# Value sums of a prompt attention: one head at a time, or two heads in turn on the two column halves of the array

## The chip, the cores and the metric

The kernel runs on one core of a Trainium2 chip. Its time is device microseconds of one launch, from the first to the last instruction and a little around them. A time stands for the median of several runs of the same program; beside it there is one profiled execution, from which all rows below come. TensorE is the matrix engine, VectorE (DVE) and ScalarE (ACT) the two engines that read its results out of PSUM, GpSimd (POOL) and SyncE (SP) issue transfers.

## The reference

One layer of a decoder works on a prompt of 1024 positions and on 8 sampled sequences. Only one part of it matters here, the stick-breaking attention over the prompt with 8 heads of 64 numbers each, in query blocks of 128 positions:

```
z = einsum('bqhd,bkhd->bhqk', qblk, k) * scale + bias
log_1m = where(visible, log_sigmoid(-z), 0)
between = cumsum(log_1m, axis=3, reverse=True) - log_1m
A = where(visible, exp(log_sigmoid(z) + between), 0)
out = einsum('bhqk,bkhd->bqhd', A, v)
```

Beside it, over the same rows, run a matrix-memory recurrence with 4 heads (mLSTM) and one output projection `concat(hm, hs) @ w_out`, whose result is scaled by a gate and added to `x`. All of this is float32. What comes after, a retrieval of experts for every token, takes most of the kernel's time and is not touched.

## The kernel before

The function `prompt_mix` is one stage of the program. The stages are blocks in which each engine has its own list of instructions; engines meet at the end of a block, and inside it they wait for each other through counters (semaphores). Every list is written by hand, in the order in which it runs.

`prompt_mix` walks over slots. A slot `g` is one query block `k` (0 to 7) and one attention head `h` (0 to 7), `g = 8 k + h`, so there are 64 slots (`SLOTS`) and a tail of eight more turns of the loop. In what follows s0 to s7 are the eight turns of a query block; "k5 s7" is the turn g = 47. The width of a slot is the visible part of the keys, `width(g) = (k + 1) * 128` columns. A head passes through the engines like this, two or three turns deep:

- TensorE, turn g: `logits(g)` makes the scores into `psZ` (L902, then a mask L903). `turn(g - 2)` transposes the weights `A` of an earlier head into `psA` (L912), which waits for ScalarE's last step on that head. `weigh(g - 3)` multiplies the turned weights `AT` with the values `V` into `psO` (L925). Then comes a piece of other work by s: mLSTM in s0 to s3 (L861 to L887), a transpose of its result in s4 (L934), and the output projection of the query block before in s5, s6 and s7 (L943: 6, 6 and 4 products of 512 columns). In s6 the next queries are turned (L850).
- VectorE, turn g: `keep_logits(g)` reads `psZ` into `zb` (L1116); `keep_turned(g - 2)` copies the part of `psA` over 512 columns (L1135, only from k4 on); a piece of mLSTM or, in s0, `rows_out`, which finishes 128 rows of the result (L1144, L1146); then `sums(g - 1)`: a running sum into `cum` (L1122) and a difference into `A` (L1126).
- ScalarE, turn g: in s3 the value sums of a whole query block go from `psO` into `hcT` (L1020), in s5 the turned mLSTM result (L1023); `keep_turned(g - 2)` copies the first 512 columns of `psA` (L999); `softplus(g)` makes four passes over the slot (L982, L983, L985, L987); `weights(g - 1)` takes the exponential of `A` (L992). In s4 it ends with `norm(k)`, thirteen small instructions (L1004 to L1008).

The value sum of a head has 64 output rows. Its stationary operand is a 128x64 piece of `V`, so a product uses one column half of the array: even heads write partitions 0 to 63 of `psO`, odd heads 64 to 127. A float32 product shows in the trace as two records, each with a load of its own; a transpose shows as one. `AT` has two buffers, and the copies into buffer `g % 2` wait for the count `av_out` of value sums done.

Of the kernel before, what the change touches and what calls it, by code (L numbers as in the profile page):

```python
# [17 lines left out]
ALU = mybir.AluOpType  # L18
ACT = mybir.ActivationFunctionType
# [7 lines left out]
P = 128  # L27
D = 1024
KD = D // P
SEQ = 1024  # L30
NT = SEQ // P
# [7 lines left out]
HS, DS = 8, 64  # L39
# [652 lines left out]


def prompt_mix(nc, io, sem, mod_d, mix_d, sq_d, x1_d, ident, cols, bm_rows, carry_all, sel_head, w_out, s_mx, s_v1, s_C, s_n, rows, s_loaded, **_):

    V1 = DM + 1
    SLOTS = NT * HS  # L700
    with ExitStack() as ctx:
        sb = lambda n, s, d=F32: ctx.enter_context(nc.sbuf_tensor(n, s, d))
        ps = lambda n, s, d=F32: ctx.enter_context(nc.psum_tensor(n, s, d))
        gate_a = sb("gate_a_rows", [P, D])
# [5 lines left out]
        V = sb("V", [P, NT, WS])  # L710
# [9 lines left out]
        den, ssq, fac = sb("den", [P, 2, HM]), sb("m_ssq", [P, HM]), sb("fac", [P, HM])  # L720
        junk = sb("junk", [P, P])
        lz, rz, zb, cum = sb("lz", [P, 2, SEQ]), sb("rz", [P, 2, SEQ]), sb("zb", [P, 2, SEQ]), sb("cum", [P, SEQ])
        A, AT = sb("A", [P, 2, SEQ]), sb("AT", [P, 2, NT, P])
        hcat, hcT = sb("hcat", [P, WM]), sb("hcT", [P, KD, P])
        xr, xy = sb("xr", [P, D]), sb("xy", [P, D])
        psZ, psA, psC = ps("psZ", [P, SEQ]), ps("psA", [P, SEQ]), ps("psC", [P, SEQ])
        psO, psE = ps("psO", [P, 512]), ps("psE", [P, 512])
        v1_of = lambda a, h: a[:, (h // 2) * 512 + (h % 2) * V1:(h // 2) * 512 + (h % 2) * V1 + V1]
# [9 lines left out]
        hs_done, t_hc, hc_done, y_out, x1_done, x1_stored = (sem(f"m_{n}") for n in ("hs_done", "t_hc", "hc_done", "y_out", "x1_done", "x1_stored"))  # L738

        z_out, z_lin, l_done, d_done, a_done, at_out, at_act, at_dve, av_out = (  # L740
            sem(f"m_{n}") for n in ("z_out", "z_lin", "l_done", "d_done", "a_done", "at_out", "at_act", "at_dve", "av_out"))
# [87 lines left out]
        def _(pe):  # L829
            banks = (psZ[:, 0:512], psZ[:, 512:1024], psA[:, 0:512], psA[:, 512:1024])  # L830
            n = 0
            for half in range(2):
                pe.wait_ge(k_in[half], 32)
                for pair in range(HS // 2):
                    if n >= 4:
                        pe.wait_ge(k_copied, n - 3)
                    for j in range(4):
                        t = half * 4 + j
# [74 lines left out]
                t.then_inc(at_out, 1)  # L913

            def weigh(g):
                k, h = divmod(g, HS)
                if g == 0:
                    pe.wait_ge(v_in, 16)
                pe.wait_ge(at_act, g + 1)
                pe.wait_ge(at_dve, g + 1)  # L920
                if h == 0 and k >= 1:
                    pe.wait_ge(hs_done, k)
                out = psO[(h % 2) * DS:(h % 2 + 1) * DS, (h // 2) * P:(h // 2 + 1) * P]
                for j in range(k + 1):
                    m = pe.matmul(out, V[:, j, h * DS:(h + 1) * DS], AT[:, g % 2, j, :], start=j == 0, stop=j == k)  # L925
                m.then_inc(av_out, 1)

            def project(k, s):
                if s == 4:
# [17 lines left out]
            queries(0)  # L947
            for g in range(SLOTS + HS):
                k, s = divmod(g, HS)
                if g < SLOTS:  # L950
                    logits(g)
                if 2 <= g < SLOTS + 2:
                    turn(g - 2)
                if 3 <= g < SLOTS + 3:
                    weigh(g - 3)
                if k < NT and s < 4:
                    mlstm(k, s)
                if k >= 1 and s >= 4:
                    project(k - 1, s)
                if s == 6 and k + 1 < NT:  # L960
                    queries(k + 1)
                if g == SLOTS - 2:
                    for h in range(HM):
                        t = pe.transpose(psE[:, h * P:(h + 1) * P], Cn[:, h, 0:DM], ident[:, :])
                    t.then_inc(c_turned, 1)

        @block.scalar
        def _(act):
            act.preload_act_table_set(EXP_LN)

            def keep_queries(k):
                act.wait_ge(t_sq, k + 1)
                act.activation(QT[:, k % 2, :, :], psE[:, :].rearrange("p (h t) -> p h t", h=HM), ACT.Copy).then_inc(c_sq, 1)

            def softplus(g):

                w = width(g)
                l, z = lz[:, g % 2, 0:w], zb[:, g % 2, 0:w]
                act.wait_ge(z_lin, g + 1)
                if g >= 2:  # L980
                    act.wait_ge(d_done, g - 1)
                act.activation(l, z, ACT.Abs)  # L982
                act.activation(rz[:, g % 2, 0:w], z, ACT.Relu)  # L983
                act.drain()
                act.activation(l, l, ACT.Exp, scale=-1.0)  # L985
                act.drain()
                act.activation(l, l, ACT.Ln, bias=1.0).then_inc(l_done, 1)  # L987

            def weights(g):
                a = A[:, g % 2, 0:width(g)]  # L990
                act.wait_ge(d_done, g + 1)
                act.activation(a, a, ACT.Exp).then_inc(a_done, 1)  # L992

            def keep_turned(g):
                n = by_act(g)
                act.wait_ge(at_out, g + 1)
                if g >= 2:
                    act.wait_ge(av_out, g - 1)
                act.activation(AT[:, g % 2, 0:n, :], psA[:, 0:n * P].rearrange("p (j t) -> p j t", t=P), ACT.Copy).then_inc(at_act, 1)  # L999

            def norm(k):
                act.wait_ge(den_done, k + 1)
                for h in range(HM):
                    act.activation(junk[:, :], num[:, h, 0:DM], ACT.Square, scale=den[:, 1, h:h + 1], accum_out=ssq[:, h:h + 1])  # L1004
                    act.drain()
                act.activation(ssq[:, :], ssq[:, :], ACT.Ln, scale=1.0 / DM, bias=EPS)
                act.drain()
                act.activation(ssq[:, :], ssq[:, :], ACT.Exp, scale=-0.5).then_inc(rs_done, 1)  # L1008

            keep_queries(0)  # L1010
            for g in range(SLOTS + HS):
                k, s = divmod(g, HS)
                if k < NT and s == 1:
                    act.wait_ge(t_qk, k + 1)
                    act.activation(qkT[:, 0:HM, :], psC[:, 0:512].rearrange("p (h t) -> p h t", h=HM), ACT.Copy).then_inc(c_qk_a, 1)
                if k >= 1 and s == 3:
                    act.wait_ge(av_out, HS * k)
                    if k >= 2:
                        act.wait_ge(y_out, k - 1)
                    act.activation(hcT[:, HM:KD, :], psO[:, :].rearrange("p (j t) -> p j t", t=P), ACT.Copy).then_inc(hs_done, 1)  # L1020
                if k >= 1 and s == 5:
                    act.wait_ge(t_hc, k)
                    act.activation(hcT[:, 0:HM, :], psC[:, 0:512].rearrange("p (j t) -> p j t", t=P), ACT.Copy).then_inc(hc_done, 1)  # L1023
                if k + 1 < NT and s == 7:
                    keep_queries(k + 1)
                if 2 <= g < SLOTS + 2:
                    keep_turned(g - 2)
                if g < SLOTS:
                    softplus(g)
                if 1 <= g <= SLOTS:  # L1030
                    weights(g - 1)
                if k < NT and s == 1:
                    act.wait_ge(w_sum, k + 1)
                    act.activation(wt[:, :, :], wt[:, :, :], ACT.Exp).then_inc(w_exp, 1)
                if k < NT and s == 4:
                    norm(k)
                if g == SLOTS - 1:
                    act.wait_ge(c_turned, 1)
                    act.activation(wt[:, :, :], psE[:, :].rearrange("p (h t) -> p h t", h=HM), ACT.Copy).then_inc(c_ready, 1)

        @block.vector
        def _(dve):
# [86 lines left out]
            def keep_turned(g):  # L1129
                n, w = by_act(g), width(g)  # L1130
                dve.wait_ge(at_out, g + 1)
                if w > n * P:
                    if g >= 2:
                        dve.wait_ge(av_out, g - 1)
                    dve.tensor_copy(AT[:, g % 2, n:w // P, :], psA[:, n * P:w].rearrange("p (j t) -> p j t", t=P))  # L1135
                    dve.drain()
                dve.sem_inc(at_dve, 1)

            def rows_out(k):
                dve.wait_ge(y_out, k + 1)  # L1140
                dve.wait_ge(xr_in, 16 * (k + 1))
                if k == 0:
                    dve.wait_ge(gate_in, 16)
                dve.tensor_tensor(xy[:, :], psC[:, :], gate_a[:, :], ALU.mult)  # L1144
                dve.drain()
                dve.tensor_tensor(xr[:, :], xy[:, :], xr[:, :], ALU.add).then_inc(x1_done, 1)  # L1146

            def count_rows():
                dve.wait_ge(table_in, 16)
# [6 lines left out]
            for g in range(SLOTS + HS + 1):  # L1156
                k, s = divmod(g, HS)
# [1411 lines left out]
```

## Time and profile before

| | |
|---|---|
| median of 3 runs | 4077.45 us (4074.0 to 4078.29) |
| profiled execution | 4072.07 us, of which span 4070.3 us |
| mean granted TensorE clock | 0.921 |
| TensorE busy with products | 86% of the span |
| VectorE, ScalarE, GpSimd busy | 68%, 22%, 39% |
| stage `prompt_mix` | from about 580 us to about 1086 us of the span |

Busy time is a sum over all stages. The stage looked at here is an eighth of the span, and in it the engines take turns at being the one that is waited for. The page's line of 40 slices shows it in slices 6 to 10 (about 102 us each).

### The profile page before, as it was taken

How to read it: one execution, taken by the hardware profiler on the slowest of the kernel's cores; microseconds unless marked ns; L12 is line 12 of the kernel's file. 1: busy time of each engine (PE TensorE's matmuls, PEld its weight loads, DVE VectorE, ACT ScalarE, POOL GpSimd, SP SyncE). 2: the span in 40 equal slices, each digit the busy share in tenths (PEclk: the TensorE clock that was granted, in tenths of full speed). 3: DMA queues.
4: the chain of work that ended last, by engine and by line, in shares of the span. 5: the costliest groups of instructions: out<-in, count | busy, mean ns of one | idle time of the engine just before them, and what ended most of it. 6: DMA issues, size and time to landing. Idle time of an engine off the chain costs nothing.

```text
span 4070.3 us, 39980 instructions
## 1 busy us (share of the span) xinstructions
PE 3492.6 (86%) x13253; PEld 1957.0 (48%) x13253; DVE 2776.0 (68%) x5292; ACT 908.0 (22%) x1917; POOL 1570.5 (39%) x1400
## 2 busy tenths in 40 slices
PE   7999958888766688895989899988998998998995
PEld 3444435555542688894444344444444444444442
DVE  1222244667441478886888888888898988987787
ACT  0111124656231035555110011101110111101110
POOL 0000000000264000000565766666666766666664
PEclk9999967899877799997999999999999999999997
DMA  8222032110264556654998999999999999999997
GB/s 301 90 88 90 33 125 74 49 42 24 70 192 118 200 197 249 242 214 153 384 340 314 378 389 373 338 356 398 383 381 360 391 388 371 350 368 402 386 385 275
DMA packets 378782, 1044.35 MB, mean 257 GB/s; under 512 B 32417, under 2 KB 115665, under 8 KB 374417
## 3 DMA queue, kind: packets, MB, share of 16 engines
q0 software_dynamic: 184336, 667.00, 43.9%
q1 hardware_dynamic: 194240, 374.80, 25.7%
q8 instruction: 107, 1.75, 0.2%
q14 instruction: 99, 0.80, 0.1%
HBM read 974.27 MB, written 67.14 MB: 256 GB/s over the span
## 4 chain that ended last, share of the span: by engine, by line
DVE 17%; DMA 15%; PE 7%; POOL 6%; DVEq 4%; issue 3%; ACT 0%; SPq 0%; ACTq 0%; POOLq 0%
DMA pick_v<-in_expert_v,ids 11%; DVE acc L2481 8%; DVE e_junk L2465 5%; PE psY L2364 4%; DVEq L2476 4%; POOL pick_u L2291 3%; DMA e_u<-in_expert_u 3%; PE psH L2351 3%; POOL pick_v L2299 2%; DVE e_away L1771 1%; DVE e_found L1774 1%; PE psU L2343 0%; DVE e_W L2430 0%; DVEq L1737 0%; DVE Y L2438 0%
## 5 line engine op out<-in xcount | busy, mean ns | idle before, releaser
L2351 PE MATMUL psH<-XT,e_uT 128*128 128x512 f32 x2048 | 968.5, 614 | 83.7 <-ACT e_uT L2388 83.7
L2364 PE MATMUL psY<-e_v,e_W 128*128 128x512 f32 x2048 | 890.9, 597 | 21.2 <-DVE e_W L2430 20.8
L2481 DVE SCALAR_TENSOR_TENSOR acc<-pick_v,pick_w,acc 128x1024 f32<-128x1024 f32 x571 | 733.6, 1285 | 247.9 <-DMA pick_v<-in_expert_v,ids 206.3
L2291 POOL DMA_INDIRECT pick_u<-in_expert_u,ids x576 | 721.5, 1253 | 390.8 <-DVE pick_dot L2465 257.5
L2299 POOL DMA_INDIRECT pick_v<-in_expert_v,ids x576 | 665.1, 1155 | 288.8 <-issue 155.7
L2465 DVE CUSTOM_DVE_ANT_0 e_junk<-pick_u,x_rows 128x1024 bf16<-128x1024 f32 x576 | 702.6, 1220 | 23.9 <-DMA pick_u<-in_expert_u,ids 12.2
L2364 PEld LDWEIGHTS psY<-e_v,e_W 128*128 128x128 f32 x2048 | 391.5, 191 | 518.0 <-issue 490.1
L2351 PEld LDWEIGHTS psH<-XT,e_uT 128*128 128x128 f32 x2048 | 381.5, 197 | 475.5 <-issue 375.3
L385 PE MATMUL ps_p<-w_in_sb,hT 128*128 128x512 f32 x1008 | 439.7, 595 | 0.0
L2388 ACT ACTIVATE e_uT<-psU 128x512 f32<-128x512 f32 x256 | 149.7, 594 | 741.6 <-PE psU L2343 741.5
L385 PEld LDWEIGHTS ps_p<-w_in_sb,hT 128*128 128x128 f32 x1008 | 190.1, 191 | 231.4 <-issue 231.2
L2343 PEld LDWEIGHTS psU<-e_ident,e_u 128*128 128x128 f32 x1024 | 133.7, 147 | 227.1 <-issue 155.5
L2392 ACT ACTIVATE pick_dot<-pick_dot 128x8 f32<-128x8 f32 x72 | 15.0, 208 | 1001.0 <-DVE pick_dot L2465 1000.8
L2343 PE MATMUL psU<-e_ident,e_u 128*128 128x128 f32 x1024 | 162.3, 283 | 80.8 <-DMA e_u<-in_expert_u 80.8
L2264 POOL DMA_DIRECT2D e_scores<-sc_d x4 | 2.4, 588 | 585.0 <-POOLq L103 585.0
L1982 PE MATMUL psG<-hot_a,hot_b 128*128 128x128 f32 x1024 | 150.8, 309 | 77.2 <-ACT hot_a L2039 77.2
L1222 POOL MEMSET s_own<- 128x512 f32 x1 | 0.5, 524 | 517.6 <-POOLq L103 517.6
L2039 ACT ACTIVATE hot_a<-hot_a,kT 128x128 f32<-128x128 f32 x512 | 156.2, 389 | 131.3 <-DVE hot_a L2118 130.8
L1982 PEld LDWEIGHTS psG<-hot_a,hot_b 128*128 128x128 f32 x1024 | 139.7, 219 | 86.6 <-ACT hot_a L2039 86.6
L1116 DVE TENSOR_SCALAR zb<-psZ,sb_bias_sb 128x128 f32<-128x128 f32 (+7 forms) x64 | 52.3, 818 | 150.0 <-PE psZ L903 148.2
L1953 PE MATMUL r_psQ<-hT_g,w_query_sb 128*128 128x128 f32 (+1 forms) x1280 | 147.4, 276 | 1.8 <-DVE hT_g L2106 1.0
L304 POOL DMA_DIRECT2D w_ada<-in_w_ada x16 | 14.5, 908 | 344.1 <-PE ps_m L356 265.3
(453 smaller groups left out, 3867.2 us busy)
## 6 DMA issues: line engine op xcount, KB each, us to landing
w_query_sb<-in_w_query SPq DMA_DIRECT2D x36, 2048.0 KB, 8.1
e_u<-in_expert_u SPq DMA_DIRECT2D x128, 512.0 KB, 8.0
e_v<-in_expert_v SPq DMA_DIRECT2D x128, 512.0 KB, 10.3
G_d<-G_stage SPq DMA_DIRECT2D x16, 2048.0 KB, 11.9
e_g<-G_d SPq DMA_DIRECT2D x32, 1024.0 KB, 25.0
w_ada<-in_w_ada POOLq DMA_DIRECT2D x16, 1024.0 KB, 10.0
w_in_sb<-in_w_in SPq DMA_DIRECT2D x7, 2048.0 KB, 19.4
pick_u<-in_expert_u,ids POOLq DMA_INDIRECT x576, 9.0
```

The costliest lines, as they stand in the source:

```text
L385: m = pe.matmul(ps_p[n % 4][:, :], hT[:, b, j, :], w_in_sb[:, j, c0:c0 + 512], start=j == 0, stop=j == KD - 1)
L1982: m = pe.matmul(psG[:, i % 2, t, :], ob[:, i % NO, t, :], oa[:, i % NO, t, :], start=True, stop=True)
L2039: m = act.activation(oa[:, i % NO, t, :], oa[:, i % NO, t, :], ACT.Copy, scale=kT[:, d % 2, 2, n * GT + t:n * GT + t + 1])
L2291: pool.indirect_dma_start(gu[:, i % NGU, :], None, io["expert_u"][0], bass.IndirectOffsetOnAxis(ids[:, q % 2, j:j + 1], 0)).then_inc(pu_in ...
L2299: pool.indirect_dma_start(gv[:, i % NGV, :], None, io["expert_v"][0], bass.IndirectOffsetOnAxis(ids[:, q % 2, j:j + 1], 0)).then_inc(pv_in ...
L2343: t = pe.transpose(psU[:, half, j * P:(j + 1) * P], u[:, a % NU, c * P:(c + 1) * P], ident[:, :])
L2351: m = pe.matmul(psH[a % 2][:, :], uT[:, a % 2, j, :], XT[:, j, :], start=j == 0, stop=j == KD - 1)
L2364: m = pe.matmul(psY[i % NY][:, :], W[:, (b * NBK + t) % NW, k * P:(k + 1) * P], v[:, t, half_cols(half)], start=t == 0, stop=t == NBK - 1)
L2388: act.activation(uT[:, a % 2, 4 * half:4 * half + 4, :], psU[:, half, :].rearrange("p (j e) -> p j e", e=P), ACT.Copy).then_inc(u_kept, 1)
L2465: dve.tensor_tensor_reduce(junk[:, :], gu[:, i % NGU, :], xg[:, :], 1.0, 0.0, ALU.mult, ALU.add, dot[:, i // PB % 2, i % PB:i % PB + 1]).t ...
L2476: dve.drain()
L2481: dve.scalar_tensor_tensor(out=sums_q, in0=gv[:, i % NGV, :], scalar=wgt[:, m % 2, o:o + 1], in1=sums_q, op0=ALU.mult, op1=ALU.add).then_i ...
```

## The change

The value sums of two heads are issued together. `weigh` now runs in even turns only, for the heads h - 1 and h, and goes over the key tiles in the outer loop and over the two heads in the inner one, so that successive products lie on the two column halves in turn. Since the even head's turned weights have to stay one turn longer, `AT` gets a third buffer; the 4 KB per partition that it takes are those of `xy`, and `rows_out` now uses `cum` instead, with one more drain of VectorE behind it. The counter `av_out` goes up by two for each pair.

```diff
-    SLOTS = NT * HS
+    SLOTS, NAT = NT * HS, 3
...
-        A, AT = sb("A", [P, 2, SEQ]), sb("AT", [P, 2, NT, P])
+        A, AT = sb("A", [P, 2, SEQ]), sb("AT", [P, NAT, NT, P])
...
-        xr, xy = sb("xr", [P, D]), sb("xy", [P, D])
+        xr = sb("xr", [P, D])
...
             def weigh(g):
+
                 k, h = divmod(g, HS)
-                if g == 0:
+                if g == 1:
                     pe.wait_ge(v_in, 16)
                 pe.wait_ge(at_act, g + 1)
                 pe.wait_ge(at_dve, g + 1)
-                if h == 0 and k >= 1:
+                if h == 1 and k >= 1:
                     pe.wait_ge(hs_done, k)
-                out = psO[(h % 2) * DS:(h % 2 + 1) * DS, (h // 2) * P:(h // 2 + 1) * P]
                 for j in range(k + 1):
-                    m = pe.matmul(out, V[:, j, h * DS:(h + 1) * DS], AT[:, g % 2, j, :], start=j == 0, stop=j == k)
-                m.then_inc(av_out, 1)
+                    for i in (h - 1, h):
+                        m = pe.matmul(psO[(i % 2) * DS:(i % 2 + 1) * DS, (i // 2) * P:(i // 2 + 1) * P], V[:, j, i * DS:(i + 1) * DS],
+                                      AT[:, (k * HS + i) % NAT, j, :], start=j == 0, stop=j == k)
+                m.then_inc(av_out, 2)
...
-                if 3 <= g < SLOTS + 3:
+                if 3 <= g < SLOTS + 3 and g % 2 == 0:
                     weigh(g - 3)
...
-                if g >= 2:
-                    act.wait_ge(av_out, g - 1)
-                act.activation(AT[:, g % 2, 0:n, :], psA[:, 0:n * P].rearrange("p (j t) -> p j t", t=P), ACT.Copy).then_inc(at_act, 1)
+                if g >= NAT:
+                    act.wait_ge(av_out, g - NAT + 1)
+                act.activation(AT[:, g % NAT, 0:n, :], psA[:, 0:n * P].rearrange("p (j t) -> p j t", t=P), ACT.Copy).then_inc(at_act, 1)
...
-                dve.tensor_tensor(xy[:, :], psC[:, :], gate_a[:, :], ALU.mult)
-                dve.drain()
-                dve.tensor_tensor(xr[:, :], xy[:, :], xr[:, :], ALU.add).then_inc(x1_done, 1)
+                dve.tensor_tensor(cum[:, :], psC[:, :], gate_a[:, :], ALU.mult)
+                dve.drain()
+                dve.tensor_tensor(xr[:, :], cum[:, :], xr[:, :], ALU.add).then_inc(x1_done, 1)
+                dve.drain()
```

The copy of `keep_turned` on VectorE changes as the one on ScalarE does. In the changed kernel the line numbers behind `weigh` are larger: L925 is L926, L934 is L936, L943 is L945.

On TensorE, in query block k7, the turns s5 to s7 stood like this before (L912 the transposes, L925 the value sums of one head, L943 the projection, L902 and L903 the scores):

```order
L912 MATMUL psA<-ident,A 128x128 x8
L925 MATMUL psO<-AT,V 64x128 x8
L943 MATMUL psC<-w_out_sb,hcT 128x512 x6
L902 MATMUL psZ<-KT,QT 128x512 x2
L903 MATMUL psZ<-hide,ident_h 128x128
L912 MATMUL psA<-ident,A 128x128 x8
L925 MATMUL psO<-AT,V 64x128 x8
L943 MATMUL psC<-w_out_sb,hcT 128x512 x6
L964 MATMUL psE<-ident,Cn 128x128 x4
L902 MATMUL psZ<-KT,QT 128x512 x2
L903 MATMUL psZ<-hide,ident_h 128x128
```

and stand like this in the changed kernel:

```order
L912 MATMUL psA<-ident,A 128x128 x8
L945 MATMUL psC<-w_out_sb,hcT 128x512 x6
L902 MATMUL psZ<-KT,QT 128x512 x2
L903 MATMUL psZ<-hide,ident_h 128x128
L912 MATMUL psA<-ident,A 128x128 x8
L926 MATMUL psO<-AT,V 64x128 x16
L945 MATMUL psC<-w_out_sb,hcT 128x512 x6
L966 MATMUL psE<-ident,Cn 128x128 x4
L902 MATMUL psZ<-KT,QT 128x512 x2
L903 MATMUL psZ<-hide,ident_h 128x128
L912 MATMUL psA<-ident,A 128x128 x8
L945 MATMUL psC<-w_out_sb,hcT 128x512 x4
```

The eight products of s5 have moved into s6; s5 and s7 have none.

The second place is the end of the stage on TensorE, behind the last scores. Before:

```order
L943 MATMUL psC<-w_out_sb,hcT 128x512 x4
L912 MATMUL psA<-ident,A 128x128 x8
L925 MATMUL psO<-AT,V 64x128 x8
L912 MATMUL psA<-ident,A 128x128 x8
L925 MATMUL psO<-AT,V 64x128 x16
L934 MATMUL psC<-ident,hcat 128x128 x4
L943 MATMUL psC<-w_out_sb,hcT 128x512 x16
```

In the changed kernel:

```order
L945 MATMUL psC<-w_out_sb,hcT 128x512 x4
L912 MATMUL psA<-ident,A 128x128 x8
L926 MATMUL psO<-AT,V 64x128 x16
L912 MATMUL psA<-ident,A 128x128 x8
L926 MATMUL psO<-AT,V 64x128 x16
L936 MATMUL psC<-ident,hcat 128x128 x4
L945 MATMUL psC<-w_out_sb,hcT 128x512 x16
```

The last sixteen products were two heads one after the other and are now the two heads in turn.

## Rows read from the trace of the kernel before

**Rows 1.** Stretches: length; busy PE, PEld, DVE, ACT, POOL; granted clock; DMA share, GB/s

```profile
580.00:1064.00 484.00, 411.45 (x1797) 258.77 (x1796) 281.06 (x489) 275.39 (x505) 0.00 (x0) 0.86 0.19 60
846.50:901.00 54.50, 46.97 (x234) 28.96 (x232) 35.75 (x56) 35.62 (x56) 0.00 (x0) 1.00 0.07 25
869.00:874.80 5.80, 3.57 (x23) 2.41 (x22) 3.56 (x7) 4.65 (x15) 0.00 (x0) 1.00 0.01 3
1013.70:1017.10 3.40, 1.33 (x9) 0.77 (x8) 2.73 (x3) 2.38 (x6) 0.00 (x0) 1.00 0.00 0
1017.10:1020.50 3.40, 3.40 (x17) 3.07 (x16) 1.99 (x6) 3.13 (x11) 0.00 (x0) 0.50 0.00 0
```

**Rows 2.** Who waited for whom, 580 to 1070 us: total, times, longest

```profile
DVE zb L1116 <- PE psZ L903: 148.2, 53, 7.0
PE psA L912 <- ACT A L992: 33.2, 23, 6.3
PE psC L861 <- DVE xr L1146: 13.5, 6, 2.4
```

**Rows 3.** Timeline of k5 s7: start, duration in us, what, idle before it

```profile
891.44 1.02 DVE L1116 TENSOR_SCALAR zb<-psZ,sb_bias_sb 128x768 f32<-128x768 f32 x1 [5.29 <-PE psZ L903]
891.99 1.52 PE L925 MATMUL psO<-AT,V 128*64 128x128 f32 x12
893.45 3.70 PE L943 MATMUL psC<-w_out_sb,hcT 128*128 128x512 f32 x8
```

**Rows 4.** Timeline, the value sums of s7, first (k1) and last (k6)

```profile
659.13 0.65 PE L925 MATMUL psO<-AT,V 128*64 128x128 f32 x4
659.72 3.70 PE L943 MATMUL psC<-w_out_sb,hcT 128*128 128x512 f32 x8
...
962.32 1.74 PE L925 MATMUL psO<-AT,V 128*64 128x128 f32 x14
964.00 3.70 PE L943 MATMUL psC<-w_out_sb,hcT 128*128 128x512 f32 x8
```

**Rows 5.** Timeline, s5 of k5, of k4 and of k7

```profile
872.53 1.53 PE L925 MATMUL psO<-AT,V 128*64 128x128 f32 x12
874.14 0.58 ACT L1023 ACTIVATE hcT<-psC 128x512 f32<-128x512 f32 x1
874.82 5.39 PE L943 MATMUL psC<-w_out_sb,hcT 128*128 128x512 f32 x12 [0.76 <-issue]
...
808.64 0.60 ACT L1023 ACTIVATE hcT<-psC 128x512 f32<-128x512 f32 x1
809.61 6.73 PE L943 MATMUL psC<-w_out_sb,hcT 128*128 128x512 f32 x12
...
1018.84 0.58 ACT L1023 ACTIVATE hcT<-psC 128x512 f32<-128x512 f32 x1
1020.97 5.42 PE L943 MATMUL psC<-w_out_sb,hcT 128*128 128x512 f32 x12
```

**Rows 6.** Timeline, k7 s1, then k3 s3

```profile
982.21 2.09 PE L925 MATMUL psO<-AT,V 128*64 128x128 f32 x14
984.61 1.13 PE L871 MATMUL psC<-Cn,qkT 128*128 128x129 f32 x8 [0.32 <-DVE qkT L1062]
...
739.45 1.16 PE L887 MATMUL psC<-vd,mx 128*128 128x129 f32 x8 [0.17 <-DVEq L1081]
```

**Rows 7.** Timeline of the stage's end

```profile
1057.05 5.44 PE L925 MATMUL psO<-AT,V 128*64 128x128 f32 x32
1062.53 0.60 ACT L1020 ACTIVATE hcT<-psO 128x512 f32<-128x512 f32 x1 [4.77 <-PE psO L925]
```

**Rows 8.** Groups by line and a timeline: products on column tiles in other stages

```profile
L1542 PE MATMUL a_psO<-past_V,s_mx 128*64 128x512 f32 x128 | 34.2, 694 | 38.7 <-DMA past_V<-in_cache_sb_v,past_rows 38.7
L1572 PE MATMUL a_psZ<-w_out_sb,a_hcT 128*64 128x512 f32 x32 | 16.6, 686 | 0.3 <-DVE a_hcT L1678 0.3
168.66 3.69 PE L356 MATMUL ps_m<-w_ada,c_cols 128*32 128x256 f32 x64
```

More of the change, by code:

```diff
@@ L1132, in keep_turned @@
                 if w > n * P:
-                    if g >= 2:
-                        dve.wait_ge(av_out, g - 1)
-                    dve.tensor_copy(AT[:, g % 2, n:w // P, :], psA[:, n * P:w].rearrange("p (j t) -> p j t", t=P))
+                    if g >= NAT:
+                        dve.wait_ge(av_out, g - NAT + 1)
+                    dve.tensor_copy(AT[:, g % NAT, n:w // P, :], psA[:, n * P:w].rearrange("p (j t) -> p j t", t=P))
                     dve.drain()
```

## The prediction

> **What bounds the kernel now.** I read the busy time of the whole stretch first, then who waited for whom, then the order of time inside single turns. In the 484 us in which the slots run, TensorE is busy for 411.45 us, VectorE for 281.06 and ScalarE for 275.39, and the mean granted clock is 0.86 [rows 1]. That looks like a stage bound by TensorE. The waits say more: VectorE stands 148.2 us for the scores of L903, but TensorE stands 33.2 us for ScalarE's exponential and 13.5 us for `rows_out` too [rows 2]. So some turns end on TensorE and others on the loop through VectorE and ScalarE, and only the first kind can gain. The order of time tells which. In k5 s7 TensorE goes from the value sums to the projection without a gap, and VectorE had waited 5.29 us for the mask ahead of them [rows 3]; with the projection in them, s6 and s7 are of this kind from k1 on. In s0 the mLSTM transposes wait for `rows_out` (the 13.5 us of rows 2), in s2 to s4 TensorE waits for ScalarE (most of the 33.2 us), in s1 for VectorE's `qkT` [rows 6]. In s5 the projection waits for ScalarE's copy into `hcT` [rows 5].
>
> **What two column halves are worth.** A head's value sum in k5 is 12 records in 1.52 us, or about 0.11 us from one record to the next [rows 3]. No row of this kernel shows 128-column products on two halves in turn, so I bound it. In the attention of the sampled sequences, L1542 alternates between the two halves with 512 columns: 128 records in 34.2 us, 0.267 us each. L1572 has the same shape on one half only: 32 in 16.6 us, 0.519 us each [rows 8]. That is a factor of 1.94. With 512 columns a load has four times as long to hide, but L356, on four column tiles with 256 columns, passes a record every 3.69 / 64 = 0.058 us, each with its load [rows 8], and two heads in turn need one every 0.11 / 2 = 0.055 us. The ends are a factor of 1 (nothing overlaps) and of 2; I take 1.9, since both rows lie there. A pair of heads then costs about one head, plus one record (0.11 us) to start and end.
>
> The Trainium skill (TensorE: Matmul & The Clock Gate, section on packing small matmuls) speaks against this: it says that a weight load overlaps running products only where the row groups differ, and the two halves here share all their rows. By that page a pair would cost as much as two heads, and the sum below would be near zero. The trace differs: L1542 has the same row groups on both halves and halves its time [rows 8].
>
> **The sum, turn by turn.** Half of the turns lose their value sum, the odd ones; the even ones keep about what they had.
>
> - s7, k1 to k6: the value sum stands alone between the transposes and the projection. From its first record to the projection's it takes 659.72 - 659.13 = 0.59 us in k1 and 964.00 - 962.32 = 1.68 us in k6 [rows 4]; four steps of 0.22 us lie between, so the six sum to 6.8 us. Twelve records at 0.109 us would be 1.31 us where k5 shows 893.45 - 891.99 = 1.46 us [rows 3], so entering or leaving the half-array form costs some 0.1 us, and in turns without a value sum that goes at the other side too: 6.8 + 0.6 = 7.4 us. What could be late next is ScalarE and VectorE, and they have 5.29 us of cover [rows 3]. In k0 s7 the turn is short and at half clock: 0.5 us. In k7 s7 the next transposes wait for ScalarE anyway: nothing.
> - s5: the value sum has been hiding the wait for `hcT`. In k5 it runs from 872.53, the copy ends at 874.14 + 0.58 = 874.72, and the projection starts at 874.82 after 0.76 us of idle [rows 5]. Without the sum the idle grows by what the sum took: nothing is gained, and so in k1, k2 and k6. In k7 the copy ends at 1019.42 but the projection starts at 1020.97 [rows 5], 1.5 us later; in k4 the same two are 809.24 and 809.61, 0.4 us, and with 0.1 us for k3 (an estimate, k4's pattern at less width) s5 gives 2.0 us.
> - s1: L871 waits for `qkT` already with 2.09 us of value sum ahead of it, 0.32 us in k7 [rows 6]. The wait takes the sum's place: nothing. s3 is the same with the mLSTM numerator in `qkT`'s place: L887 waits 0.17 us for it behind the value sum of k3 [rows 6].
> - s0, s2, s4: the pair comes later than one head did by 0.1 us, behind waits of over 1 us: nothing. s6 is bound by TensorE: 7 x 0.11 = 0.8 us lost.
> - The end: the last two heads are 32 records in 5.44 us, and ScalarE waits 4.77 us for them, with the last projection behind it [rows 7]. Half of that is 2.7 us gained.
> - The third buffer: the copy of head g waits for the value sum of head g - 3, which TensorE has issued ahead of the transposes that the copy reads. So it can't be what comes last. The extra drain in `rows_out` stands behind its signal, and VectorE has 3 us of cover in s0: nothing. The sum through `cum` adds no instruction.
>
> Together 7.4 + 0.5 + 2.0 + 2.7 - 0.8 = 11.8 us.
>
> **What the clock takes back.** TensorE is now idle for longer between its products. The granted clock is at 1.00 through 1013.7 to 1017.1, where TensorE is busy for 1.33 of 3.40 us, and at 0.50 in the 3.4 us behind [rows 1]; that is 2.4 and then 1.2 GHz. In k5 s5 TensorE is busy 3.57 of 5.80 us and the clock stays up [rows 1]. Without the 1.46 us of value sum it is busy for 2.1 of 5.8 us, 36%, which is no more than the 39% ahead of the fall. A fall there lands on the projection: in k4 its 12 records took 6.73 us, partly at half clock, where 5.39 is the full-clock time [rows 5], so 1.3 us each. I count three such new falls in s5 (k2, k5, k6) and one in the middle turns of some of k4 to k7, where it hits either slack or the scores: 3 x 1.3 + 1 = 5 us. The bounds are 0 and ten falls, 13 us.
>
> So 11.8 - 5 = 7 us, from 4072.07 us of the profiled execution to 4065 us. That execution lies 5.4 us under the median of the runs; against the median, 4077.45, the forecast is 4070.5 us. The stage ends in a barrier and everything later moves up with it.
>
> **The rivals.**
> 1. *The clock takes little.* The falls come where TensorE has slack, or the paired products keep it up. For it: from 846.5 to 901 us the clock stayed at 1.00, with TensorE busy for 46.97 of 54.5 us [rows 1]. Then -12 us: 4065.5.
> 2. *The clock takes all, slower.* Each odd turn of s1 to s5 has one to two microseconds less work, and if the granted clock falls once more in both s3 and s5 of k2 to k7, 12 falls at 1.3 us are 16 us: +4 us, 4081. It decides from nine falls on (9 x 1.3 = 11.8). Against it: at half clock TensorE's products fill its gaps, so a fall ends soon. The Trainium skill (TensorE: Matmul & The Clock Gate, the table of what matters for kernels) warns of this: idle gaps between bursts of products bring the clock down. The trace agrees in the row at 1017.1 [rows 1].
> 3. *The halves don't overlap* at 128 columns, because two loads don't fit behind 0.11 us of product. Then a pair costs two heads: s7 still gains 7.4 us, s6 loses the same sum plus 1.7 us for k7, the end gains nothing, s5 gives 2.0 and the clock may still fall: between 0 and +4 us, about 4079.
>
> **How the numbers follow.** The forecast has 0.50, its own range being -3 to -11 us; rival 1 has 0.20, rival 2 0.18, rival 3 0.07, and 0.05 is for what I don't see. A measurement of this kernel tells a change of 0.2%, 8.2 us, from none. Faster by more than that are rival 1 and a third of the forecast, 0.37; slower are the far half of rival 2 and some of the rest, 0.11; within it 0.52. The range runs from rival 1's -16.5 to +5.5 us: 4061 to 4083 us.
>
> **What the profile after would show.** L926 with about half of L925's busy time for as many records at like clock: right on overlap. s7 of k1 to k6 shorter by 0.7 to 1.8 us with the mask's waiter still waiting over 2 us. L945 of s5 starting at once after L1023 and an idle time of 2 us before it in k5 and k6 instead of 0.76. The end: 32 records in 2.7 to 3 us. The clock: more half-clock stretches between s1 and s5, and L945 of s5 over 6 us in some blocks. Wrong would be a pair that takes twice a head's time, a wait for `av_out` in the copies, or a granted clock over this stage that stays at 0.86.

## The result: slower by a quarter of a per cent

The changed kernel takes 4087.56 us (median of 19 runs, 4077.7 to 4092.05), the kernel before 4076.92 us in the same session (19 runs, 4063.56 to 4081.22). The ratio is 1.0027, 95% interval 1.002 to 1.0035: 11 us slower. The forecast was 7 us faster, with a range up to 4083 us; the time lies above it. The profiled execution took 4091.91 us with a span of 4090.2 us.

Stretch and waits of the changed kernel, as in [rows 1] and [rows 2]. Columns of the first row: length; busy PE, PEld, DVE, ACT, POOL; granted clock; DMA share and GB/s.

```profile
580.00:1064.00 484.00, 399.53 (x1752) 239.33 (x1749) 277.42 (x486) 272.56 (x501) 0.00 (x0) 0.77 0.17 57
```

```profile
DVE zb L1118 <- PE psZ L903: 165.9, 58, 6.6
ACT AT L1001 <- PE psA L912: 124.4, 56, 6.3
...
PE psA L912 <- ACT A L994: 23.9, 15, 6.5
```

The mean granted clock of TensorE fell from 0.86 to 0.77. VectorE waits longer for the scores than before, 165.9 against 148.2 us, although TensorE has less to do.

The overlap came as forecast. The group of the value sums in the changed kernel, and then in the kernel before (both 580 to 1085 us; count, busy us, mean ns, idle us ahead):

```profile
L926 PE MATMUL psO<-AT,V 128*64 128x128 f32 x576 | 50.1, 333 | 0.9 <-DVEq L1138 0.9
```

```profile
L925 PE MATMUL psO<-AT,V 128*64 128x128 f32 x576 | 92.0, 317 | 0.0
```

576 records take 50.1 us instead of 92.0, at a lower clock. And s7 gains as forecast. Timeline of the changed kernel in k5 s7 (start, duration, what, idle before it), to be held against [rows 3]:

```profile
902.14 0.82 PE L912 MATMUL psA<-ident,A 128*128 128x128 f32 x6
902.34 1.02 DVE L1118 TENSOR_SCALAR zb<-psZ,sb_bias_sb 128x768 f32<-128x768 f32 x1 [5.29 <-PE psZ L903]
902.80 3.60 PE L945 MATMUL psC<-w_out_sb,hcT 128*128 128x512 f32 x8
```

The projection now follows the transposes after 0.66 us. The loss is elsewhere. I measured each turn from the start of one mask record (L903) to the next, and summed them by s over k1 to k7 (s7: k1 to k6), in the profiled executions:

| us | s0 | s1 | s2 | s3 | s4 | s5 | s6 | s7 | clock |
|---|---|---|---|---|---|---|---|---|---|
| before | 61.4 | 50.7 | 45.2 | 41.2 | 42.2 | 81.2 | 63.0 | 40.8 | 0.86 |
| changed | 62.1 | 62.1 | 45.0 | 47.1 | 42.8 | 84.8 | 63.1 | 32.8 | 0.76 |

s7 gives 8.0 us, and s1, s3 and s5, the other turns without a value sum, take 11.4, 5.9 and 3.6. The last column is the mean granted clock from the first mask to the last. Each row is one execution, and s4 and s5 trade with each other: in k5 they last 6.83 and 11.58 us before and 7.94 and 10.48 us changed, 18.4 us together in both. So the 3.6 us of s5 say less than the other two. The stage as a whole, from its first to its last instruction, went from 516.1 us (567.3 to 1083.4) to 529.1 us (567.4 to 1096.5). The spans of these two executions differ by 19.9 us, so another 7 lie outside the stage; the medians, 11 us apart in all, don't confirm those.

What happens in s1 is plain in k5. First TensorE before, then the changed kernel with the VectorE rows that it waits for:

```profile
843.35 1.28 PE L912 MATMUL psA<-ident,A 128*128 128x128 f32 x5
844.55 2.20 PE L925 MATMUL psO<-AT,V 128*64 128x128 f32 x10
846.70 1.15 PE L871 MATMUL psC<-Cn,qkT 128*128 128x129 f32 x8
847.68 1.12 PE L875 MATMUL psE<-qkT 128*128 128x128 f32 x8
848.73 1.55 PE L902 MATMUL psZ<-KT,QT 64*128 64x512 f32 x4
```

```profile
851.56 1.28 PE L912 MATMUL psA<-ident,A 128*128 128x128 f32 x5
854.08 0.69 DVE L1064 COPY qkT<-psC 128x512 f32<-128x512 f32 x1
854.91 2.06 PE L871 MATMUL psC<-Cn,qkT 128*128 128x129 f32 x8 [2.07 <-DVE qkT L1064]
856.76 1.91 PE L875 MATMUL psE<-qkT 128*128 128x128 f32 x8
858.60 2.93 PE L902 MATMUL psZ<-KT,QT 64*128 64x512 f32 x4
861.46 0.29 PE L903 MATMUL psZ<-hide,ident_h 128*128 128x128 bf16 x1
```

The transposes last 1.28 us in both, and both turns begin at half clock. Before, ten records of value sum, 2.20 us of them, fill the wait for `qkT`, and what follows runs at full clock: 1.15, 1.12 and 1.55 us. In the changed kernel TensorE stands 2.07 us, L871 starts as long after the transposes (854.91 - 851.56 = 3.35 us, as 846.70 - 843.35 before), and then the same three groups take 2.06, 1.91 and 2.93 us. Their sum grows by 3.1 us, which is what the turn grows by. The granted clock of the two stretches, before and changed:

```profile
843.30:850.20 6.90, 6.90 (x37) 5.47 (x36) 6.36 (x13) 3.75 (x5) 0.00 (x0) 0.77 0.10 37
```

```profile
851.50:861.50 10.00, 7.93 (x28) 5.64 (x28) 6.44 (x13) 5.11 (x7) 0.00 (x0) 0.50 0.02 7
```

### The profile page after: what moved, and what is told of

It is laid out like the page before. It is cut to its first block, busy times and chain, and to the rows that moved or that the text cites. A ratio compares the mean times of both kernels' runs of the same rounds, so it can differ in the third digit from the quotient of the medians.

```text
span 4090.2 us, 39955 instructions
## 1 busy us (share of the span) xinstructions
PE 3479.9 (85%) x13253; PEld 1938.7 (47%) x13253; DVE 2777.0 (68%) x5292; ACT 907.8 (22%) x1917; POOL 1571.5 (38%) x1400
## 4 chain that ended last, share of the span: by engine, by line
DVE 15%; DMA 15%; PE 9%; POOL 6%; DVEq 4%; issue 3%; SPq 0%; ACT 0%; POOLq 0%; ACTq 0%
DMA pick_v<-in_expert_v,ids 11%; DVE acc L2484 7%; PE psY L2367 5%; DVE e_junk L2468 4%; DMA e_u<-in_expert_u 4%; PE psH L2354 4%; POOL pick_u L2294 4%; DVEq L2479 3%; POOL pick_v L2302 3%; DVE e_away L1774 1%; DVE e_found L1777 1%; PE psU L2346 1%; DVE e_W L2433 0%; DVEq L1740 0%; DVE e_ia L1734 0%
## 5 line engine op out<-in xcount | busy, mean ns | idle before, releaser
L1118 DVE TENSOR_SCALAR zb<-psZ,sb_bias_sb 128x128 f32<-128x128 f32 (+7 forms) x64 | 52.3, 818 | 166.9 <-PE psZ L903 165.9
```

## The experiments

The theory: the time goes where the granted clock stays at half (1.2 GHz instead of 2.4), because turns with neither value sums nor anything in their place leave TensorE idle for longer. The rivals were that the buffers cost something, and that moving two heads into one turn does. Ratios are to the kernel before on the same chip, from 5 to 12 executions of each new kernel, with 95% intervals; 0.1% is 4 us. `A` stands for the changed kernel. The experiments ran on three chips, so two new kernels of different groups are compared only through their ratios. The diffs show the decisive lines; they are against `A` unless said otherwise.

**Buffers alone.** The order of before with `NAT = 3`, `cum` as scratch and the drain:

```diff
-                if 3 <= g < SLOTS + 3 and g % 2 == 0:
+                if 3 <= g < SLOTS + 3:
                     weigh(g - 3)
```

with `weigh` again for one head, on `AT[:, g % NAT]` (not shown).

> Value sums one head per turn as before; only the third buffer of AT, cum as scratch and the extra drain of the change. Clock theory (the change lost its time to half-clock stretches that the emptier odd turns cause): no difference from before, 0 +/- 3 us, granted clock from 580 to 1064 us at 0.86 as before. Rival (the buffers, the scratch or the drain cost the time): +11 us.

Measured: 0.9999 (0.9987 to 1.0011). The buffers cost nothing that this interval of 5 us either way can show, and a cost of 11 us is out. The clock forecast missed a little: 0.84 from 580 to 1064 us, not 0.86. This profiled execution, at 4083.20 us the slowest of its eleven, has a stage of 520.8 us, 4.7 us longer than before, and turns that differ from before by up to 2.5 us (s5: 78.7), with the same products in the same turns. One profile can be off by that much, and smaller differences between turns below mean little.

**Pairs, but one head after the other.**

```diff
-                for j in range(k + 1):
-                    for i in (h - 1, h):
+                for i in (h - 1, h):
+                    for j in range(k + 1):
```

> The change, but with the two heads of a pair one after the other, so that nothing overlaps on the two column halves. TensorE then has the product time of before, only moved. Clock theory: clock of the stage back to about 0.85; s7 of k1 to k6 gains 7.4 us, s6 loses about as much, so -2 to +5 us against before, which is faster than the change itself (+11). Rival (moving two heads into the even turns is what costs, whatever the clock does): slower than the change, +15 to +20 us.

Measured: 1.0012 (1.0003 to 1.0021), clock from 580 to 1064 us 0.82. That is 5 us slower than before, at the upper edge of the forecast, and the clock came only half of the way back. Undoing the overlap in `A` seems to make it faster (1.0012 against 1.0027; the intervals just meet, and the chips differ); the rival's +15 to +20 us are out. s6 goes up to 68.0 us and s7 stays at 32.8; s1, which has no value sum here either, is still at 59.1 us. What comes back is s0: 54.1 us instead of `A`'s 62.1. There the two heads one after the other take 2.02 us instead of 1.31 and fill part of the wait for `rows_out`. In k5:

```profile
841.17 2.02 PE L926 MATMUL psO<-AT,V 128*64 128x128 f32 x20
844.80 1.06 PE L861 MATMUL psC<-ident,mx 128*128 128x128 f32 x8 [1.61 <-DVE xr L1148]
```

The wait is 1.61 us instead of `A`'s 2.31, and the turn takes 7.90 us instead of 10.21.

**The value sum once more where it stood.** Each odd turn makes the even head's sum too, without a signal; the pair overwrites it. `again` (not shown) is the `weigh` of the kernel before without its signal.

```diff
+                if 3 <= g < SLOTS + 3 and g % 2 == 1:
+                    again(g - 3)
```

> The change, and in each odd turn the even head's value sum is made once more than needed, where it stood before (its result is overwritten by the pair). Odd turns have the product time of before, even turns have the overlapped pair. Clock theory: clock of the stage back to 0.85 or more, time 0 +/- 4 us against before, so about 10 us faster than the change although TensorE does 288 more records. Rival (the pairs or their place cost): +11 us or more, the extra products make it no faster.

Measured: 1.0001 (0.9992 to 1.001). The sharpest of the tests: 288 records that nobody reads take away all of `A`'s loss, with the pairs and their overlap still in place. The group of the repeats and the stretch of this kernel:

```profile
L940 PE MATMUL psO<-AT,V 128*64 128x128 f32 x288 | 50.2, 334 | 0.0
```

```profile
580.00:1064.00 484.00, 410.79 (x2087) 257.46 (x2086) 281.66 (x489) 275.43 (x505) 0.00 (x0) 0.86 0.19 60
```

The clock is back at 0.86, and the turns are those of before within 0.8 us each (s1 50.9, s3 41.2, s5 81.2, s7 40.8).

**Pairs only where TensorE is waited for.** Single heads in all turns but s7, whose head is paired in s0, and a pair at the end. `weigh` takes one head or two (its new body is not shown).

```diff
-                if 3 <= g < SLOTS + 3 and g % 2 == 0:
-                    weigh(g - 3)
+                late = s == 0 and 8 <= g or g == SLOTS + 2
+                if 3 <= g < SLOTS + 3 and not (s == 7 or g == SLOTS + 1):
+                    weigh(g - 3, int(late))
```

> Only the turn s7, where the scores were waited for, gives its value sum away: it is paired with the next head's in s0; the last two heads of the stage are a pair too. All other turns have one head each as before. Clock theory: the clock of the stage stays at about 0.86, s7 gains 7.4 us and the end 2.7, so -7 to -10 us against before. Rival (pairs cost something of their own): -3 us or less.

Measured: 0.9988 (0.9977 to 0.9999), 5 us faster than before. s7 gives its 8.0 us, the clock stays at 0.86, s1 at 50.9 us. That is less than the 7 to 10 us expected, and the interval hardly excludes no gain at all; in the profiled execution the stage is 7.8 us shorter (508.3 us).

**The repeat in s1 alone, and in s3 and s5 alone.** Both with `again` as above.

```diff
+                if 3 <= g < SLOTS + 3 and s == 1:
+                    again(g - 3)
```

> The change, with the even head's value sum made once more than needed in s1 alone (its result is overwritten by the pair); s3, s5 and s7 have no value sum. If the clock that is low behind the wait of s0 is what costs, and only the turn it falls into matters, s1 goes back from 62 to about 51 us summed over k1 to k7, the rest stays as in the change: 0 +/- 4 us against before, 11 less than the change. Rival (the place does not matter, only how much is streamed in all): a third of the way back, about +7 us.

```diff
+                if 3 <= g < SLOTS + 3 and s in (3, 5):
+                    again(g - 3)
```

> The change, with the even head's value sum made once more than needed in s3 and s5, not in s1 and s7 (its result is overwritten by the pair). If the turn matters: s3 and s5 go back by 6 and 4 us (summed over k1 to k7), s1 stays at 62 us, so about +2 us against before. Rival (only the amount matters): two thirds of the way back, +4 us; then s1 shortens too.

Measured: 1.0009 (0.9997 to 1.002) for s1, 0.999 (0.998 to 1.0001) for s3 and s5. The first is as forecast where it was filled, s1 goes from 62.1 to 51.3 us; s3 is at 47.9 us, and s4 and s5 (44.2 and 86.0) together last 130.2 (`A` 127.6). The second was forecast at +2 us and came out at -4: s3 goes to 44.2, s4 to 39.5, s5 to 82.4, and s1 falls to 58.7 us without a repeat of its own. In time both theories of place miss that; the rival, that only the amount matters, did have s1 shorten too. Why s1 fell by 3.4 us is open: between s5 and the next s1 lie s6 and s7, which from k1 on are at full clock in `A` and in this kernel alike, so a clock carried over from s5 can't be it; and one profile alone moved s1 by 1.6 us (52.3 with the buffers alone).

**Unread products in the wait of s0.** On top of the kernel with pairs in s7 only, from k2 on:

```diff
                     if k >= 2:
+                        for _ in range(2):
+                            pe.matmul(psE[:, :], ident[:, :], KT[:, 0, 0:512], start=True, stop=True)
                         pe.wait_ge(x1_done, k - 1)
```

> The kernel in which only s7 gives its value sum away, and in s0 two products of 512 columns that nothing reads, ahead of the wait for rows_out. They fill 1.7 us of a wait of 2.3 us. Clock theory: the clock no longer falls behind s0, s1 runs at full clock for most of its length, the clock of the stage goes to 0.90 or more, s1 shrinks from 51 to about 45 us: -6 us against the kernel without them, -11 against before. Rival (before's falls behind s0 are without cost, since s1 ends on VectorE): no gain, -4 us against before as without them.

Measured: 0.9944 (0.9929 to 0.996), 4052.38 us against 4075.8. That is twice what I expected, and most of it comes from s0 itself: 63.2 to 51.4 us; s1 goes to 47.1. The clock of the stage is 0.89. k5 s0 without and with the fill:

```profile
834.62 1.29 PE L861 MATMUL psC<-ident,mx 128*128 128x128 f32 x8 [2.32 <-DVE xr L1148]
835.84 2.07 PE L865 MATMUL psE<-bm_rows,sel_head 4*128 4x128 f32 x8
837.84 2.92 PE L902 MATMUL psZ<-KT,QT 64*128 64x512 f32 x4
```

```profile
828.89 1.98 PE L860 MATMUL psE<-KT,ident 128*128 128x512 f32 x4
831.19 1.09 PE L863 MATMUL psC<-ident,mx 128*128 128x128 f32 x8 [0.31 <-DVE xr L1150]
832.21 1.15 PE L867 MATMUL psE<-bm_rows,sel_head 4*128 4x128 f32 x8
833.29 1.55 PE L904 MATMUL psZ<-KT,QT 64*128 64x512 f32 x4
```

Without it TensorE stands 2.32 us and the products after it run at half clock (2.07 and 2.92 us); with it they take 1.15 and 1.55 us. The mLSTM transposes start no earlier for it: 4.26 us after the mask of the turn with the fill, 4.34 without. The clock of that stretch and the next in the filled kernel is 1.00:

```profile
826.90:834.80 7.90, 7.59 (x52) 4.82 (x52) 5.99 (x6) 4.92 (x7) 0.00 (x0) 1.00 0.19 71
834.80:841.50 6.70, 5.49 (x37) 4.19 (x36) 6.26 (x13) 3.83 (x6) 0.00 (x0) 1.00 0.34 115
```

**More fills**, on top of the last kernel, in s3 to s5 from k4 on:

```diff
+                if 4 <= k < NT and s in (3, 4, 5):
+                    for _ in range(1 if s == 3 else 2):
+                        pe.matmul(psE[:, 0:256], ident[:, :], KT[:, 0, 0:256], start=True, stop=True)
```

> As the last one, and from k4 on also one (s3) or two (s4, s5) products of 256 columns that nothing reads, ahead of the transposes, where TensorE waits for ScalarE for 1 to 2 us. Clock theory: the clock of the stage near 0.95, s2 to s5 shorter by some 2 us a block, -15 us against before. Rival (the fills come out of TensorE's own time in the turns where ScalarE isn't late): no faster than the kernel with the fill in s0 alone.

Measured: 0.9935 (0.992 to 0.995), clock of the stage 0.92. In time it can't be told from the last one, as the rival said: s4 gains 3.8 us and s5 loses as much. s4 and s5 together last 123.8 us in both kernels, although the clock rose from 0.89 to 0.92 (0.95 was forecast). What else ends these two turns was not looked into.

**The fill on the kernel before, and on the change.** The same two added lines in each.

> The kernel before with nothing but the two unread products in s0. Clock theory: the fill is worth the same 12 us in s0 and 4 us in s1 as behind the kernel that pairs in s7 alone: -14 to -18 us against before. Rival (the fill needs s7's shorter turn to pay): -5 us or less.

> The change with the two unread products in s0. Clock theory: s0 and s1 lose most of what the low clock costs them (s0 62 to 51, s1 62 to about 52 us), s3 and s5 stay long (47 and 85 us): -8 to -14 us against before, some 20 faster than the change. Rival (the empty s1 makes the clock fall all the same): s1 stays near 60 us, about 0 us against before.

Measured: 0.9966 (0.9953 to 0.9978) on the kernel before; 1.0003 (0.9993 to 1.0013) on `A`. s0 goes to 51.1 and 51.4 us in the two. On the kernel before s1 goes to 46.1 as well, and the time is within the forecast. On `A` the forecast of -8 to -14 us missed and the rival's 0 us came true: s1 is still at 57.1 us and s3 goes up to 51.7. In k5 the clock is now at 1.00 through s0, at 0.79 in s1 (`A` 0.50) and at 0.69 in s3 (`A` 1.00): it falls later instead.

**The fill and the repeats in s1, s3 and s5**, both on `A`.

> As the last one, and the even head's value sum once more than needed in s1, s3 and s5. If clock and only clock makes the difference between pairs and single heads, this equals the kernel that pairs in s7 alone with the fill, -22 us against before, within 4 us. Rival (pairs are worth something in s2, s4 or the end beyond that): -26 us or better.

Measured: 0.9957 (0.9944 to 0.9971). That is -17.5 us, a little outside the -22 +/- 4 us expected. The interval overlaps that of the kernel that pairs in s7 alone with the fill (0.9929 to 0.996), and the rival's -26 us are out: pairs in the other turns are worth nothing more.

**Control: narrow fills**, 16 columns instead of 512, against the kernel with pairs in s7 alone and the fill:

```diff
-                            pe.matmul(psE[:, :], ident[:, :], KT[:, 0, 0:512], start=True, stop=True)
+                            pe.matmul(psE[:, 0:16], ident[:, :], KT[:, 0, 0:16], start=True, stop=True)
```

> Control: pairs in s7 alone, and two unread products in s0 of 16 columns instead of 512. The same instructions and waits, next to no streaming. Clock theory: no effect, as without a fill, -5 us against before, s0 at 63 us. Rival (the fill helps in another way than by keeping TensorE busy, such as by the order or by a later start of the transposes): -22 us as with 512 columns.

Measured: 0.9973 (0.9963 to 0.9983). In the profile s0 is at 63.4 us and the clock at 0.85, as without a fill, so what brings s0 down is the streaming and not the order. The time is 6 us better than I expected, though, a third of what the wide fill gives over no fill; its interval just meets that of the kernel without fills (0.9977 to 0.9999). The stage is no shorter in its profile (509.4 against 508.3 us), but the profiled execution, 4072.38 us, is the slowest of its eleven (median 4061.18), so it can't show where those 6 us are. Whether they are real stays open.

## Why the prediction was wrong, by its own steps

- *What two column halves are worth*: right. I took 1.9; 576 records took 50.1 us at clock 0.77 against 92.0 us at 0.86, and at full clock 32 of them, each with a load of its own, took 1.97 us where 16 had taken 1.96 (last section). The sentence on row groups in the Trainium skill (TensorE: Matmul & The Clock Gate, on packing small matmuls) does not hold for these two column tiles, by the 50.1 us. The prediction's "by that page a pair would cost as much as two heads" rests on that one sentence; the same section's table of measured speedups has column tiles gain.
- *s7*: right, 7.4 us forecast and 8.0 measured. (Between k1 and k6 there are five steps of 0.22 us, not four; the sum of 6.8 is right.) *s6*: 0.8 us forecast, 0.1 measured.
- *The third buffer, the scratch, the drain*: right, nothing within 5 us.
- *s1, "the wait takes the sum's place: nothing"*: this is the step that failed most. The wait did take its place, to the hundredth in k5. But I looked only at where L871 would start and not at the speed at which it and the products behind it would run, 3.8 us of them at full clock in k5. s1 costs 11.4 us. Before, s1 too began at half clock; what ended it there was the value sum, as the repeat in s1 alone shows (51.3 us). The clause on rival 2, that at half clock the products fill the gaps and a fall ends soon, did not hold here: k5 s1 stayed at half clock for all its 10.0 us.
- *s3*: "is the same", and the same error: 5.9 us instead of nothing, of which the repeats in s3 and s5 gave back 2.9.
- *s5*: 2.0 us of gain and 4 of clock forecast, so 2 lost; 3.6 measured. Only in part where I put it: of the three turns in which I counted a fall, k2 and k6 had one (mean clock 0.69 and 0.86, both 1.00 before), but k5 stood idle 2.21 us ahead of the projection as forecast and kept its clock (5.39 us, as before), while k3, with 12.95 us instead of 9.22, lost most.

```profile
885.71 5.39 PE L945 MATMUL psC<-w_out_sb,hcT 128*128 128x512 f32 x12 [2.21 <-issue]
```

- *The end*: 2.7 us forecast, 1.0 measured. The transposes to the last projection took 8.6 us before (1055.18 to 1063.81) and take 7.6 now (1069.28 to 1076.90). The pair takes 3.46 us, but it starts 0.90 us later, since it needs both heads' copies, and the earlier head's products used to hide that copy. Before, and then changed:

```profile
1055.18 1.94 PE L912 MATMUL psA<-ident,A 128*128 128x128 f32 x8 [6.28 <-ACT A L992]
...
1063.81 13.97 PE L943 MATMUL psC<-w_out_sb,hcT 128*128 128x512 f32 x32 [0.73 <-ACT hcT L1023]
```

```profile
1069.28 1.94 PE L912 MATMUL psA<-ident,A 128*128 128x128 f32 x8 [6.46 <-ACT A L994]
1072.12 3.46 PE L926 MATMUL psO<-AT,V 128*64 128x128 f32 x32 [0.90 <-DVEq L1138]
1075.61 0.60 ACT L1022 ACTIVATE hcT<-psO 128x512 f32<-128x512 f32 x1 [3.77 <-PE psO L926]
...
1076.90 13.97 PE L945 MATMUL psC<-w_out_sb,hcT 128*128 128x512 f32 x32 [0.73 <-ACT hcT L1025]
```

- *What the clock takes back*: three falls at 1.3 us and one more for 1 us, 5 us in all. It took about 21: s1, s3 and s5 together grew by 20.9 us in the profiled executions. This is the term of the sum that was too small, by the step of s1 above: no fall was counted in s1. The price of a fall came from a projection that was half through it; in s1 the whole turn ran at half clock, 3.1 us in k5 alone. Rival 2, the clock takes all, was what happened. Its mechanism was right, and its +4 us too small, since it left s1 out of the falls too.
- *The range*: its lower end is put down to "rival 1's -16.5", but rival 1 stands at -12 us; the other 4.5 us are explained nowhere. The upper end, +5.5 us, is little above rival 2's +4, and the 11 us measured lie beyond it.

The repeats show that this is the cause and not only a companion: they give TensorE work without a reader, and the whole loss goes, with every turn back to within 0.8 us. That more work in the place of idle time can make this kernel faster is shown by the fill on the kernel before as well: by the ratio 14 us.

## What to carry to other kernels

Before taking work off TensorE, look at what the work fills. Where TensorE waits anyway, a product that hides a wait may be what gives the next products full clock; in this kernel the pairing could gain only in turns where TensorE is the one waited for, and there it paid a little (0.9988). And a wait of some 2 us on TensorE ahead of a critical piece is worth an attempt at filling: two unread products in each s0 bought 14 us, more than the 7 us that the whole rearrangement was forecast to give, and with the pairing of s7 the kernel is 0.56% faster than before. Not every fill pays: those in s3 to s5 raised the clock and left the time as it was.

## What the runs showed of the hardware

- 128x128 float32 products with 64 stationary columns on the two column halves in turn run at twice the rate, at 128 moving columns too. The last but one block of value sums, one head before and two heads changed:

```profile
1046.94 1.96 PE L925 MATMUL psO<-AT,V 128*64 128x128 f32 x16
```

```profile
1060.85 1.97 PE L926 MATMUL psO<-AT,V 128*64 128x128 f32 x32
```

- At half clock TensorE stayed there through all of k5 s1, 10.0 us, while it was busy for 7.93 us of them; in k5 s1 before, with 6.90 of 6.90 us busy, it rose within the turn.
- In k5 s0 a TensorE wait of 2.32 us ahead of the mLSTM transposes was followed by half clock; the same wait cut to 0.31 us by unread products was not, nor, within s0, was it when cut to 1.61 us by the two heads one after the other. A wait of about that length is not always followed by half clock: the 2.21 us ahead of the projection in k5 s5 of the changed kernel were not.
- Where the clock falls moves: with s0 filled in the changed kernel, k5 s0 rose to 1.00 and s1 to 0.79, and s3 fell from 1.00 to 0.69.
